# Three changes to a streaming encoder step on 8 cores: a narrower own range, another place for the sample rows, another final norm

### Which function is being tuned?

```python
D_MODEL = 1024
SEQ = 2048
DEC_SEQ = 32
N_META = 16
...
    proj = xn @ w_in
    x_a, x_b, g_a, g_b = jnp.split(proj, [D_LRU, D_LRU + D_POOL, D_LRU + D_POOL + D_MODEL], axis=-1)
    c_a, conv_state = _causal_conv(x_a, conv_prev, conv_w, conv_b)
    y_a, h_last = _rg_lru(c_a, pos, h0, w_r, b_r, w_i, b_i, lam)
    y_b, pool_state = _pool_mix(x_b, pos, pool_prev, pool_w, pool_scale)
    merged = jax.nn.sigmoid(g_a) * (y_a @ w_br_a) + jax.nn.sigmoid(g_b) * (y_b @ w_br_b)
    return merged @ w_out, conv_state, h_last, pool_state
...
    y_prompt = _rmsnorm(xp, final_g)[:, N_META:]
    y_sample = _rmsnorm(xs, final_g)
```

### What was edited?

The own range shrinks from 264 to 260 columns, the sum of prompt and sample rows over 8; the tiles keep a row pitch of 264. On core 0 the sample rows now stand right behind that core's prompt rows, without a gap, so their convolution, recurrence and averages run over the wrong past at first. VectorE writes the difference between the real and the wrong past into small tiles, GpSimd works out what it did to the first 3 (convolution) or 15 (averages) sample columns, and takes it away again; the recurrence gets a corrected start. Block 0 has 408 columns instead of 414. In blocks 0 to 3 the normalized input starts at offset 0 of its row, in block 4 at offset 2 as before. The final norm's sums come out as columns, with tokens on partitions, so that root and reciprocal take 3 elements a partition; three matmuls with a unit matrix spread the result back. Around y, the strips that a (5 and 6) and y free are split after all eight y results have been drained, not among them.

```diff
-GAP = 16
-OWN = (META + SEQ + DEC + GAP) // CORES
-FIRST = OWN - DEC - GAP
+OWN = (SEQ + DEC) // CORES
+PROMPT = OWN - DEC
+PITCH = 264
 NB = 5
 W = 414
-T = NB * W
+T = META + SEQ
+BEGIN = [T - (NB - b) * W if b else 0 for b in range(NB)]
+WIDTH = [T - (NB - 1) * W] + [W] * (NB - 1)
 OWN0 = W - OWN
-START0 = T - (META + SEQ)
-SAMPLED = slice(0, DEC)
-PROMPT0 = DEC + GAP
+SAMPLE0 = W - DEC
+
+
+STARTS = [OWN * q for q in range(CORES - 1)] + [T - OWN - META]
...
+PART = [(0, P, 2 * P, w - P) for w in WIDTH]
+OWN_PART = (0, P, OWN - P)
+ROW = W + 2
+LEAD = [0] * (NB - 1) + [2]
...
-    return out + [("dn", m) for m in range(KT)] + [("n3", 0)]
+    return out + [("dn", m) for m in range(KT)] + [("n3", 0), ("n3", 1), ("n3", 2), ("r3", 0), ("idle", 0)]
...
+            def conv_patch(m):
+
+                h = m % KT
+                past, patch, prod = cpast[:, m % 2, :], cpatch[:, m % 2, :], cprod[:, m % 2, :, :]
+                pool.wait_ge(patch_clear, 2 + CH)
+                pool.wait_ge(conv_past, h + 1)
+                if h >= 2:
+                    pool.wait_ge(conv_part, 3 * h - 3)
+                    pool.wait_ge(conv_fixed, h - 1)
+                G.tensor_tensor(prod, cmat[:, :, :, h], past.unsqueeze(1).broadcast_to([P, CH, CH]), MUL).then_inc(conv_part, 1)
+                pool.wait_ge(conv_part, 3 * h + 1)
+                G.tensor_tensor(patch, prod[:, :, 0], prod[:, :, 1], ADD).then_inc(conv_part, 1)
+                pool.wait_ge(conv_part, 3 * h + 2)
+                G.tensor_tensor(patch, patch, prod[:, :, 2], ADD).then_inc(conv_part, 1)
+                pool.wait_ge(conv_part, 3 * h + 3)
+
+            def conv_fix(m):
+
+                h = m % KT
+                pool.wait_ge(tap, 3 * m + 3)
+                at = ic[:, h, SAMPLE0:SAMPLE0 + CH]
+                G.tensor_tensor(at, at, cpatch[:, m % 2, :], SUB).then_inc(conv_fixed, 1)
...
+                if n > NH - KT + 1:
+                    conv_fix(n - 2)
...
+                    G.tensor_copy(st[:, h, S_C:S_C + CH], tb[:, m % 3, width(m):width(m) + CH]).then_inc(hist_kept, 1)
                     if m >= NH - KT:
-                        last = CH + OWN0 + SAMPLED.stop
-                        G.tensor_copy(st[:, h, S_CS:S_CS + CH], tb[:, m % 3, last - CH:last]).then_inc(hist_kept, 1)
-                    G.tensor_copy(st[:, h, S_CP:S_CP + CH], tb[:, m % 3, W:W + CH]).then_inc(hist_kept, 1)
+                        conv_patch(m)
+            conv_fix(NH - 1)
...
+            def window_patch(k):
+
+                g, count = k // 2, 2 * PH
+                parts = sum(j // 2 + 2 for j in range(k))
+                pool.wait_ge(pool_past, k + 1)
+                past = ppast[:, k % 2, :]
+                src, span = past, 1
+                for q in range(g + 1):
+                    out = psum[:, q % 2, :]
+                    first = 2 * span - 1
+                    G.tensor_tensor(out[:, first:count], src[:, first:count], src[:, first - span:count - span], ADD).then_inc(pool_part, 1)
+                    parts += 1
+                    pool.wait_ge(pool_part, parts)
+                    src, span = out, 2 * span
+                G.tensor_scalar(src[:, PH:count], src[:, PH:count], 1.0 / WINDOWS[g], None, MUL).then_inc(pool_part, 1)
+                parts += 1
+                pool.wait_ge(pool_part, parts)
+                pool.wait_ge(d_done, k + 1)
+                at = sq[:, k % 2, OWN - DEC:OWN - DEC + PH]
+                G.tensor_tensor(at, at, src[:, PH:count], SUB).then_inc(d_fixed, 1)
+
+            for k in range(KT):
+                window_patch(k)
...
+            def keep_busy(count):
+                for _ in range(count):
+                    nc.tensor.matmul(bank(("idle", 0))[:, 0:P], ones[:], ones[:], start=True, stop=True)
...
             def gates(n):
                 h = n % KT
                 pe.wait_ge(tap, 3 * n + 3)
+                if n >= NH - KT:
+                    pe.wait_ge(conv_fixed, h + 1)
...
-            column_sum("n3")
+            pe.wait_ge(sq_summed, sq_index("n3", KT - 1))
+            for q, c in enumerate(OWN_PART):
+                free(("n3", q))
+                nc.tensor.matmul(bank(("n3", q))[:, 0:1], tot[:, c:c + P], ones[:, 0:1], start=True, stop=False)
+            free(("idle", 0))
+            keep_busy(2)
+            pe.wait_ge(sq_done, sq_index("n3", KT))
+            for q, c in enumerate(OWN_PART):
+                nc.tensor.matmul(bank(("n3", q))[:, 0:1], sq[:, 1, c:c + P], ones[:, 0:1], start=False, stop=True).then_inc(ready, 1)
+            keep_busy(2)
+            free(("r3", 0))
+            pe.wait_ge(final_rstd, 1)
+            for q, c in enumerate(OWN_PART):
+                mm = nc.tensor.matmul(bank(("r3", 0))[:, c:c + P], ss[:, 1, q:q + 1].broadcast_to([P, P]), eye[:], start=True, stop=True)
+            mm.then_inc(ready, 1)
...
             for k in range(KT):
                 done(("y", k))
                 A(xh[:, k, 0:OWN], bank(("y", k))[:, 0:OWN], ACT.Copy, scale=cst[:, PSC, k:k + 1]).then_inc(yb_hi, 1)
-                if k == 1:
-                    after(("a", AHEAD - 2))
-                if k == 3:
-                    after(("a", AHEAD - 1))
+            for m in (AHEAD - 2, AHEAD - 1):
+                after(("a", m))
+            for k in range(KT):
                 after(("y", k))
...
+
+            def y_scale(m):
+                act.wait_ge(sq_done, sq_index("n3", m) + 1)
+                A(ra[:, m, 0:OWN], ra[:, m, 0:OWN], ACT.Copy, scale=cst[:, GF, m:m + 1]).then_inc(y_scaled, 1)
+
             for m in range(KT):
                 act.wait_ge(*drain(("dn", m)))
                 square("n3", m)
-                act.wait_ge(sq_done, sq_index("n3", m) + 1)
-                A(ra[:, m, 0:OWN], ra[:, m, 0:OWN], ACT.Copy, scale=cst[:, GF, m:m + 1]).then_inc(y_scaled, 1)
+                if m < KT - 1:
+                    y_scale(m)
                 after(("dn", m))
-            root(("n3", 0), 0)
-            for m in range(0, KT, 2):
-                act.wait_ge(y_done, m // 2 + 1)
-                act.dma_start(dy[m], ra[:, m, 0:OWN]).then_inc(y_stored, 16)
+            done(("n3", 2))
+            first = BANK[("n3", 0)] % 8
+            A(ss[:, 0, 0:3], ps[:, first:first + 3, 0], ACT.Sqrt, bias=epsc[:, 0:1], scale=1.0 / D).then_inc(drained[BANK[("n3", 0)] % 8], 1)
+            y_scale(KT - 1)
+            for m in (0, 2):
+                act.wait_ge(y_done, m + 1)
+                act.dma_start(dy[m], result(m)).then_inc(y_stored, 16)
+            act.wait_ge(y_done, 5)
+            act.dma_start(dy[3, :, OWN:2 * OWN], result(3)[:, OWN:2 * OWN]).then_inc(y_stored, 16)
...
             def conv_edge(n):
+
                 b, h = divmod(n, KT)
-                t, name = tb[:, n % 3, :], ("xa", n)
-                if b == NB - 1:
-                    dve.wait_ge(*drain(name))
-                    V.tensor_tensor(t[:, OWN0:OWN0 + CH], t[:, OWN0:OWN0 + CH], init[:, h, I_CONV:I_CONV + CH], ADD).then_inc(conv_state, 1)
+                if b < NB - 1:
+                    return
+                dve.wait_ge(*drain(("xa", n)))
+                if n == NH - KT:
+                    dve.wait_ge(tables_in, 32)
+                if h >= 2:
+                    dve.wait_ge(conv_part, 3 * h - 5)
+                V.scalar_tensor_tensor(cpast[:, n % 2, :], tb[:, n % 3, SAMPLE0:SAMPLE0 + CH], tab[:, FLAG + CORES - 1:FLAG + CORES],
+                                       init[:, h, I_CONV:I_CONV + CH], MUL, SUB).then_inc(conv_past, 1)
...
+                sample = HALO + OWN - DEC
+                if k >= 2:
+                    dve.wait_ge(d_fixed, k - 1)
+                V.scalar_tensor_tensor(ppast[:, k % 2, 0:PH], t[:, sample - PH:sample], tab[:, FLAG + CORES - 1:FLAG + CORES],
+                                       init[:, k, I_POOL:I_POOL + PH], MUL, SUB).then_inc(pool_past, 1)
...
                 dve.wait_ge(wsum, sums + g + 1)
-                early = slice(HALO + PROMPT0, HALO + PROMPT0 + PH)
-                V.tensor_tensor(src[:, early], src[:, early], tab[:, FIX + 16 * g:FIX + 16 * g + PH], MUL).then_inc(wfix, 1)
-                dve.wait_ge(wfix, k + 1)
                 if k >= 2:
                     dve.wait_ge(d_hi, k - 1)
-                V.scalar_tensor_tensor(sq[:, k % 2, :], src[:, HALO:width], 1.0 / WINDOWS[g], t[:, HALO:width], MUL, SUB).then_inc(d_done, 1)
+                V.scalar_tensor_tensor(sq[:, k % 2, 0:OWN], src[:, HALO:count], 1.0 / WINDOWS[g], t[:, HALO:count], MUL, SUB).then_inc(d_done, 1)
...
-                if k == 1:
-                    after(("a", AHEAD - 2))
-                if k == 3:
-                    after(("a", AHEAD - 1))
-                if k:
-                    after(("y", k - 1))
+            for m in (AHEAD - 2, AHEAD - 1):
+                after(("a", m))
+            for k in range(KT):
+                after(("y", k))
             for m in range(AHEAD, KT):
                 weigh_a(m)
```

(80 more changed lines are left out.)

170 lines of the change are left out of this document (81 added, 89 removed).

### Where does the old version spend its time?

One profiled execution on the slowest core, in us unless ns is written; L12 is line 12 of the kernel. 1 busy time (PEld: TensorE's weight loads), 2 busy tenths in 40 slices (PEclk: granted clock), 3 DMA queues, 4 the chain that ended last, 5 costly groups with the idle time before them and its releaser, 6 DMA issues.

```text
span 608.8 us, 10771 instructions; the slowest of 8 cores (605.4 to 608.8 us)
## 1 busy us (share of the span) xinstructions
PE 592.6 (97%) x3996; PEld 562.7 (92%) x3996; DVE 479.3 (79%) x780; ACT 393.4 (65%) x615; POOL 40.1 (7%) x117
## 2 busy tenths in 40 slices
PE   7999999999999999999999989999999999999993
PEld 7988989889899899799999989999999999999993
DVE  4699999998998999997999877877666666644523
ACT  6669989978988887977754664556444444545410
POOL 5001011111021111100000000000000000000000
PEclk9899999999999999999999989999999999999997
DMA  8693601601511002064576675555656566544402
GB/s 219 236 298 119 172 4 66 181 1 71 140 42 70 1 1 67 5 209 142 177 209 200 185 232 174 176 174 177 201 174 185 182 185 181 178 135 168 184 1 72
DMA packets 28275, 85.10 MB, mean 140 GB/s; under 512 B 3392, under 2 KB 9920, under 8 KB 28096
## 3 DMA queue, kind: packets, MB, share of 16 engines
q1 hardware_dynamic: 27072, 82.92, 43.9%
q10 hardware_dynamic: 1152, 1.49, 0.8%
HBM read 83.16 MB, written 1.24 MB: 139 GB/s over the span
## 4 chain that ended last, share of the span: by engine, by line
PE 71%; DVE 16%; issue 6%; ACT 4%; DMA 3%; DVEq 0%; SPq 0%; ACTq 0%
PE ps L386 63%; PE ps L459 7%; DVE ring L830 4%; DMA wraw<-dw 3%; DVE ic L890 3%; ACT ring L552 2%; DVE a L994 1%; DVE tb L868 1%; DVE ic L883 1%; PE ps L451 1%; DVE ra_odd L955 1%; DVE ra L1155 1%; DVE dm L1006 1%; DVE ic L937 0%; ACT dm L661 0%
## 5 line engine op out<-in xcount | busy, mean ns | idle before, releaser
L386 PE MATMUL ps<-xh,ring 128*128 128x414 f32 (+2 forms) x1296 | 302.5, 325 | 4.9 <-ACT xh L562 1.9
L386 PEld LDWEIGHTS ps<-xh,ring 128*128 128x128 f32 x1296 | 220.3, 190 | 11.1 <-issue 5.8
L386 PE MATMUL ps<-xl,ring 128*128 128x414 f32 (+2 forms) x720 | 204.8, 315 | 0.0
L830 DVE TENSOR_TENSOR ring<-wraw,ring 128x1024 fp32r<-128x1024 f32 x122 | 147.2, 1217 | 19.1 <-ACT ring L552 19.1
L386 PE MATMUL ps<-yh,ring 128*128 128x264 f32 x848 | 155.9, 284 | 0.0
L552 ACT ACTIVATE ring<-wraw 128x1024 fp32r<-128x1024 f32 x122 | 126.0, 1048 | 17.1 <-DMA wraw<-dw 16.8
L386 PEld LDWEIGHTS ps<-yh,ring 128*128 128x128 f32 x848 | 131.6, 188 | 0.0
L386 PEld LDWEIGHTS ps<-xl,ring 128*128 128x128 f32 x720 | 127.4, 190 | 4.0 <-issue 3.8
L386 PE MATMUL ps<-yl,ring 128*128 128x264 f32 x424 | 120.1, 283 | 0.0
L890 DVE SCALAR_TENSOR_TENSOR ic<-tb,cst,ic 128x414 f32<-128x414 f32 x120 | 77.3, 645 | 3.8 <-DVE ic L890 0.5
L386 PEld LDWEIGHTS ps<-yl,ring 128*128 128x128 f32 x424 | 79.9, 188 | 0.0
(11 more groups left out here) (143 smaller groups left out, 567.2 us busy)
## 6 DMA issues: line engine op xcount, KB each, us to landing
wraw<-dw SPq DMA_DIRECT2D x122, 512.0 KB, 4.6
x<-dx SPq DMA_DIRECT2D x38, 207.0 KB, 3.6
wraw<-dt SPq DMA_DIRECT2D x12, 512.0 KB, 4.7
ra_odd<-dt SPq DMA_DIRECT2D x3, 512.0 KB, 9.0
gw<-dgw SPq DMA_DIRECT2D x1, 1024.0 KB, 8.4
dy<-ra SPq DMA_DIRECT2D x4, 132.0 KB, 2.2
dy<-ra ACTq DMA_DIRECT2D x4, 132.0 KB, 2.5
wraw<-dw SPq DMA_DIRECT2D x2, 256.0 KB, 7.2
```

The lines of the kernel that those rows point to most:

```text
L386: mm = nc.tensor.matmul(out, wt[:, c * P:(c + 1) * P], v, start=(first and q == 0), stop=(last and q == 2))
L830: V.tensor_tensor(lo, wraw[:, r % RAW, :], hi.bitcast(f32), SUB).then_inc(raw_used[r % RAW], 1)
```

### How fast was the old version?

| what | us |
|---|---|
| median of 3 runs (lowest, highest) | 609.66 (609.21, 610.43) |
| the profiled execution's own time | 610.58 |
| its span, slowest core (core 7) | 608.8 |
| spans of the other seven cores | 605.4 to 606.5 |
| TensorE busy, core 7 | 592.6 (97%) |
| VectorE busy | 479.3 (79%) |
| ScalarE busy | 393.4 (65%) |
| GpSimd busy | 40.1 (7%) |

### What was predicted before the run?

TensorE was taken to bound stage two, never idle from 370 to 590 us. Gains of 4.8 + 0.6 + 1.3 + 1.5 = 8.2 us gave about 601.4 us, range 598.5 to 604.5.

### Faster or slower?

The edit saved 0.81% of the run time.

The kernel after takes 604.41 us in the median of 4 runs (604.21 to 604.62), the one before 609.55 us beside it; the ratio is 0.9919, 95% interval 0.9907 to 0.9932. That is 5.1 us, where 8.2 were forecast. On the chip of the last three experiments it was 603.99 against 609.09 us (0.9910, 0.9889 to 0.9930). The profiled execution took 604.62 us, and its spans lie between 599.4 and 602.8 us over the cores.

What follows compares the result with a forecast made beforehand.

Steps and rivals of the forecast that it cites:

- Columns: Stage two, 2784 TensorE matmuls: four columns fewer save 1.67 to 1.83 ns each, 4.6 to 5.1 us, taken as 4.8.
- GpSimd, counted as nothing: Block 4 and under gb and xb: GpSimd's new work and waits lie under over 4 us of TensorE, counted as nothing.
- the way to lose: Last eight heads' gates and averages: late GpSimd corrections, a microsecond or more each, and slower TensorE clock give about 612 us.
- The end: Final norm: 3.5 us of sums, root and reciprocal become 2.1 to 2.3 us, a gain of 1.3 us.
- y: Around y: draining before weight splits ends TensorE's waits, 0.6 us on most cores, up to 3 on core 7; taken as 1.5.
- Block 0: 192 matmuls six columns narrower save 0.5 us, and block 0's gates some 0.1 us more: 0.6 us.

Runs made afterwards that it cites:

- the last three experiments: The kernel after: unchanged, 603.78 to 604.12 us; result rows padded from 260 to 264 columns, 603.13 to 603.33; weight splits back among y's drains, 603.99 and 604.53.

### Why was the prediction wrong: less gain a column than forecast, and two costs that were counted as nothing?

The direction was right and the gains came where they were sought, except in block 0; the sum of 8.2 us was 3 us too large, and 604.41 us is at the very end of the stated range of 598.5 to 604.5. The kernel became 5.1 us faster mainly because the own range is four columns narrower: in the profiled runs, the stretches of ga to a (0 to 6) and of b to dn took 1.7 and 1.9 us less. Some 0.4 us of that were late starts of single matmuls in ga, gb and xb that went away; the other 3.2 us, of the 4.4 us by which the median core's span fell (605.9 to 601.5 us), are shorter matmuls. For g, u and dn, 1.5 us of it, a run that varied the width alone bears this out (0.8 and 1.5 ns less a matmul for four columns); for the rest it is read from the two traces.

- **Columns, the step that failed.** The forecast put 4/2.4 = 1.67 ns on each of 2784 matmuls, 4.6 us, or 5.1 if all their cost scaled, and took 4.8. Some 3.3 us came, the 0.1 us around y counted in: 0.9 to 1.1 ns a matmul in g, u and dn, but 3.4 in xb. With the widths of g, u and dn varied inside the kernel before, 264 columns took 0.1208 us and 260 took 0.1200 in g and u, 0.8 ns less; in dn it was 0.1218 and 0.1203. Counted in columns of 1/2.4 ns, one matmul of g or u costs its own columns and a surplus, which changes with the width: 26 at 264, 29 at 262, 28 at 260. The forecast took the surplus for fixed (or for proportional) and had only one width's row. The linear rule is nearly right over 24 columns (0.1208 to 0.1120 us from 264 to 240), not over 4. The Trainium skill, "TensorE: Matmul & The Clock Gate", section "Back-to-back issue gap", gives N / 2.4 + 2.5 ns for an isolated warm matmul, by which four columns are worth 1.67 ns and, as an estimate, 260 columns take 110.8. The trace has 120.0 ns at 260 columns. The Trainium skill says in the same section that in a stream of weight loads and matmuls both set the spacing; the 120.0 ns and the floor of 111 to 112 ns from 240 columns down fit that, but no run here changed the weight load.
- **GpSimd, counted as nothing.** The corrections were said to hide under heads that take TensorE over 4 us. The room is there, but the correction of a head's first three sample columns can only begin when its taps are done, and its gates wait for just that: for head 38, 0.44 us of GpSimd and 0.1 us until the gates begin. With the correction of the convolution left out, the stretch at the end of block 4 fell from 30.97 to 30.01 us. So it costs 0.96 us, some 0.3 us at each of three heads' gates; against the kernel before the stretch lost 0.6 us. The forecast named this as the way to lose, with a microsecond for each of eight heads; in the end it was one in all.
- **The end.** The shorter norm itself came nearly as forecast: from the last square to the scaling it takes 2.48 us instead of 3.62, and the first store is issued 1.16 us sooner behind the last matmul; 1.3 were forecast. The median core ended 0.8 us sooner behind that matmul, the two slowest cores not at all. There the program ended 11.4 and 11.5 us behind the last matmul (10.6 to 11.3 over the cores before), because the last two stores now write rows of 1040 bytes and land late (the last one after 4.7 and 4.8 us). With the result's rows padded, those of the last two stores to 1056 bytes, every core ended after 9.2 to 9.6 us, and the time fell by another 0.8 us. The forecast looked at when stores begin, and not at what they write.
- **y.** The forecast wanted the drains of y ahead of the weight splits to end TensorE's waits there, and took that for 1.5 us of the time. The waits went: the stretch of y, a (7) and the first job of b fell from 11.9 to 14.5 us to 11.5 to 11.7, though one core took 12.1 when the kernel ran again, and core 7, which had lost its clock there, no longer stands out. Putting the old order back into the kernel after gave 603.99 and 604.53 us against 603.99 unchanged, so in these two runs it was worth 0 and 0.5 us; the new order alone in the kernel before could not be seen in the time (ratio 0.9995, 0.9976 to 1.0014, on a chip of unsteady clock). Why the waits are shorter with the old order in the new kernel (11.5 to 12.8 us) than in the old one (11.9 to 14.5) stays open.
- **Block 0.** 0.6 us were forecast for six columns less. Its matmuls took 0.1844 instead of 0.1856 us in jobs without a wait, 0.2 us for 192 of them, and TensorE stood idle longer among the first loads (3.3 us against 2.7 in the median core). In blocks 1 to 3, whose width did not change, a matmul even went from 0.1856 to 0.1880 us in such jobs, and the three blocks took 0.16 us more. From the first large matmul to number 865, in the middle of block 4, the two kernels are level (218.63 and 218.73 us). The change also moved the input of blocks 0 to 3 from offset 2 of its row to offset 0, and block 4, which kept offset 2, kept its 0.1855 us; that the offset costs the 2.4 ns is not shown.

### What carries over to other kernels?

Before paying for a few columns less, time the two widths side by side inside the real stream, by giving different widths to equal jobs of one run: a few columns can be worth half of their streaming time (0.8 ns for four in g and u here), and below some width (240 here) nothing. Look also at jobs whose width did not change. A correction on an idle engine still costs its latency where the next job waits for exactly that result. When a length changes, look at the rows that the DMA then writes: an odd length at the very end of a kernel can cost more than the arithmetic in front of it saved.

### What did the runs show of the hardware?

- With the result stored in eight parts of 130 KB, rows of 1040 bytes packed without a gap, a store took 4.1 to 5.8 us to land on seven cores and 2.7 to 3.0 on one, and the program ended up to 13.8 us behind its last matmul; 132 KB in rows of 1056 bytes took 2.2 to 3.2 us on the same chip. Two stores of 1040-byte rows at the end of the kernel after were enough for 1 to 2 us on some cores.
- A matmul of 264 columns (0.1208 us) was cheaper than one of 262 (0.1214), and those of 192 to 240 columns all took 0.111 to 0.112 us, each with a new load of 128x128 weights.
- Matmuls of one width differed: 260 columns in ga took 121.1 ns on three cores of the kernel after and 120.0 on five, and 414 columns took 188.0 ns in blocks 1 to 3 and 185.5 in block 4. The reason was not tried.
- One chip granted its TensorEs less than the full clock in many stretches while they were busy without a break: on core 4 of the kernel before with the new order around y alone the mean was 0.89 from 112 to 211 us, with no idle time. The kernel before took 622.4 us there and 609 on the two others.

The windows of that run, core 4: busy time, matmuls or instructions of each engine, granted clock, DMA share, GB/s.

```profile
50.00:112.00 62.00, 61.93 (x296) 53.99 (x294) 60.04 (x101) 58.15 (x94) 8.36 (x22) 1.00 0.28 73
112.00:211.00 99.00, 99.00 (x443) 88.62 (x443) 87.97 (x141) 82.18 (x130) 13.87 (x32) 0.89 0.25 71
```

TensorE has no gap in the second window and yet a lower clock than in the first; what takes the clock away there was not tried.
